# Pool folds ahead of the first own tile's q projection, and new orders in stages 5 to 7 and the tail of a streaming attention block

## The chip, the cores and the metric

One Trainium2 chip, 8 cores, one program on all of them; each core computes 4,096 of the 32,768 rows. The metric is the time in device microseconds (us) of the slowest core.

## The reference

```python
def reference(x, c, norm_g, w_ada, b_ada, w_in, q_norm_g, k_norm_g, rel_bias, w_pool, pool_scale, w_out):
    for l in range(DEPTH):                       # DEPTH = 1; x is (4, 8192, 1024) f32
        shift, scale, gate = jnp.split(c @ w_ada[l] + b_ada[l], 3, axis=-1)
        h = rms_norm(x, norm_g[l]) * (1.0 + scale[:, None, :]) + shift[:, None, :]
        proj = h @ w_in[l]                       # q, k, v, u: 512 columns each, z: 1024
        ...
        q = rms_norm(q by heads of 64, q_norm_g[l]); k = rms_norm(k by heads of 64, k_norm_g[l])
        a_out = chunk_attention(q, k, v, rel_bias[l])      # chunk of 64, itself and 8 chunks to the left
        p_out = multiscale_pool(u, w_pool[l], pool_scale[l])
        y = jnp.concatenate([a_out, p_out], axis=-1) * jax.nn.silu(z)
        x = x + gate[:, None, :] * (y @ w_out[l])
    return x
```

## The kernel before

Each core works through 36 tiles of 128 rows: tiles 0 to 3 are a halo that gives only keys and values (and u of tile 3), tiles 4 to 35 are its own. Stage s projects tile s (q, k, v, u, z), computes scores and attention of tile s-1, and sends an older tile through the output projection; the work of each engine is one fixed list, and semaphores tie the lists together. The matrices of the pool are folded into the weights of u once, in eight pieces (`fold_pool` on TensorE in f32, `cast_u` on ScalarE), while the weights of q and z are still being loaded. The gate row is summed in eight pieces (`gate_sum`) and multiplied into the output weights (`fold_gate`) between the work of stages 5 to 8. Four banks of PSUM go in turn to the projections, the transposes and the pool's `conv`: the next writer of a bank waits until its last reader is done. `SUMS` and `FOLDS` say at which point of which stage the pieces of the gate are done; stage s of the loops is the one with a = s, b = s-1.

Of the kernel before, what the change touches and what calls it, by code (L numbers as in the profile page):

```python
# [16 lines left out]
NHALO = 4  # L17
# [31 lines left out]
BY_PE = (0, 2, 4, 5, 6)  # L49


SUMS = {(NHALO + 1, 8): (0,), (NHALO + 2, 0): (1, 2), (NHALO + 2, 2): (3,), (NHALO + 2, 6): (4, 5), (NHALO + 3, 0): (6,), (NHALO + 3, 2): (7,)}
FOLDS = {(NHALO + 3, 6): (0,), (NHALO + 3, 7): (2, 4), (NHALO + 3, 8): (6,)}


# [6 lines left out]
LAST = NT - 1  # L62
# [27 lines left out]
def build_program():  # L90
# [28 lines left out]
    with ExitStack() as st:  # L119
# [127 lines left out]
        def q_bank(j):  # L247
            return 0 if j >= STEADY else 1
# [14 lines left out]
        def h_bank(j):  # L263
            return 0 if j <= NHALO + 2 else BHT
# [61 lines left out]
        def _(sp):  # L326
# [22 lines left out]
            def load_x(j):  # L349
                if j >= XR:  # L350
                    sp.wait_ge(S["h_set"], j - XR + 1)
                src = xh[j * 128:(j + 1) * 128, :] if j < NHALO else xo[(j - NHALO) * 128:(j - NHALO + 1) * 128, :]
                sp.dma_start(out=xt[j % XR][:], in_=src).then_inc(S["x_in%d" % (j % XR)], 16)
# [44 lines left out]
            sp.dma_start(out=biasT[:].rearrange("p a b -> p (a b)"), in_=biasT_d).then_inc(S["bias_in"], 16)  # L398
            for dst, src in ((Ac0, Ac0_d), (Ap0, Ap0_d), (Ac, Ac_d), (Ap, Ap_d)):
                sp.dma_start(out=dst[:], in_=src).then_inc(S["band_in"], 16)  # L400
            load_x(8)
            sp.wait_ge(S["ng_set"], 1)
            sp.wait_ge(S["z_in0"], 16)
            for m in range(8):
                load_gate(m)
                if m == 3:
                    load_x(9)
            for kc in range(8):
                load_out(kc)
            load_x(10)  # L410
# [73 lines left out]
        def _(pe):  # L484
# [28 lines left out]
            def proj(j, n, b, done, reader, count):  # L513
                take(b)
                for kc in range(8):
                    weights(j, n, kc)
                    m = pe.matmul(bank[b][:, :], lhsT=hT_of(j)[:, kc, :], rhs=Wb[:, n, kc, :], start=(kc == 0), stop=(kc == 7))  # L517
                m.then_inc(S[done], 1)
                held[b] = (reader, count)
# [17 lines left out]
            def turn_q(j):  # L537
                pe.wait_ge(S["qn_set"], no(j))
                take(BQT)
                for hp in range(4):  # L540
                    t = pe.transpose(out=bank_bf[BQT][:, hp * 128:(hp + 1) * 128], in_=qkn[(j % 2) * 2][:, hp * 128:(hp + 1) * 128], identity=ident[:])
                t.then_inc(S["q_turned"], 1)
                held[BQT] = ("qT_set", no(j))
# [235 lines left out]
            fold_pool(2)  # L779
            fold_pool(3)  # L780
            turn_k(NHALO)
            proj(NHALO, 0, q_bank(NHALO), "q_mm", "qn_set", 1)
            fold_pool(4)
            fold_pool(5)
            fold_pool(6)
            fold_pool(7)
            turn_h(NHALO + 1, h_bank(NHALO + 1))
            proj(NHALO - 1, 3, u_bank(NHALO - 1), "u_mm", "u_set", 1)
            turn_q(NHALO)
            proj(NHALO, 3, at("u", NHALO), "u_mm", "u_set", 2)  # L790


            b, a = NHALO, NHALO + 1
            scores(b, 0)
            pe.wait_ge(S["hT_set"], a + 1)
            proj(a, 0, q_bank(a), "q_mm", "qn_set", no(a))
            proj(a, 1, k_bank(a), "k_mm", "kn_set", a + 1)
            scores(b, 1)
            proj(a, 2, at("v", a), "v_mm", "v_set", no(a))
            pv(b, 0)  # L800
# [34 lines left out]
            scores(b, 4)  # L835
            pv(b, 2)
            proj(a, 4, z_bank(a, 0), "z0_mm", "z0_set", no(a))
            conv(b)
            pv(b, 3)
            proj_zT(a, z_bank(a, 1))  # L840
            conv(a)
            pv(b, 4)

# [67 lines left out]
            for s in range(STEADY, LAST + 1):  # L911
# [21 lines left out]
                scores(b, 4)  # L933
                proj(a, 4, z_bank(a, 0), "z0_mm", "z0_set", no(a))
                proj_zT(a, z_bank(a, 1))
            conv(LAST)
            scores(LAST, 0)
            scores(LAST, 1)
            for u in range(NU):
                pv(LAST - 1, u)  # L940
            outp(LAST - 2, 0)
            scores(LAST, 2)
            scores(LAST, 3)
# [18 lines left out]
        def _(act):  # L962
# [136 lines left out]
            cast_u(2)  # L1099
            cast_u(3)  # L1100
            copy_kT(NHALO)
            square_q(NHALO)
            cast_u(4)
            cast_u(5)
            cast_u(6)
            cast_u(7)
            copy_hT(NHALO + 1)
            copy_u(NHALO - 1)
            copy_qT(NHALO)
            stats(NHALO + 2)  # L1110
            copy_u(NHALO)
            for s in range(NHALO + 1, STEADY):
                a, b, c, nxt = stages(s)
                expo(b, 0)
                square_q(a)
                square_k(a)
                if c is not None and not by_dma(c):
                    copy_yT(c)
                expo(b, 1)
                copy_v(a)  # L1120
                copy_u(a)
                if s + 2 < NT:
                    stats(s + 2)
                expo(b, 2)
                if s == NHALO + 2:
                    tanh_z(b, 0)
                if s == NHALO + 3:
                    gate_half(0)
                if not by_dma(a):
                    copy_qT(a)  # L1130
                expo(b, 3)
                if s == NHALO + 2:
                    tanh_z(b, 1)
                if s == NHALO + 3:
                    gate_half(1)
                if not by_dma(a):
                    copy_kT(a)
                if nxt is not None and not by_dma(nxt):
                    copy_hT(nxt)
                expo(b, 4)  # L1140
                j = gated(s)[-1]
                tanh_z(j, 0)
                tanh_z(j, 1)
            for s in range(STEADY, LAST + 1):
                a, b, c, nxt = stages(s)
# [23 lines left out]
        def _(dve):  # L1169
# [180 lines left out]
            shift_h(NHALO + 1)  # L1350
            sum_q(NHALO)
            norm_q(NHALO)

            def set_up(s, k):
                for kc in SUMS.get((s, k), ()):
# [5 lines left out]
            for s in range(NHALO + 1, STEADY):  # L1361
                a, b, c, nxt = stages(s)
                outs = emitted(s)
                for j in gated(s - 1)[-1:]:
                    gate_z(j, 1)
                if c is not None:
                    y_att(c)
                for j in gated(s - 1)[-1:]:
                    y_pool(j)
                if a is not None:  # L1370
                    sum_q(a)
                if nxt is not None:
                    scale_h(nxt)
                set_up(s, 0)
                if a is not None:
                    sum_k(a)
                    norm_q(a)
                set_up(s, 1)
                if nxt is not None and nxt not in ON_POOL:
                    shift_h(nxt)  # L1380
                set_up(s, 2)
                if b is not None:
                    if b == NHALO:
                        dve.wait_ge(S["bias_in"], 16)
                    add_bias(b, 2)
                set_up(s, 3)
                if a is not None:
                    norm_k(a)
                set_up(s, 4)
                if s == NHALO + 2:  # L1390
                    gate_z(b, 0)
                set_up(s, 5)
                if a is not None and NSLOT <= a < NSLOT + NHALO:
                    dve.wait_ge(S["pv_mm"], unit(a - 2, 4))
                    dve.memset(Vaug[:, a % NSLOT, :, 64:65], 1.0).then_inc(S["vone_set"], 1)
                if b is not None:
                    add_bias(b, 3)
                set_up(s, 6)
                if outs:
                    residual(outs[0], 0)  # L1400
                if a is not None and by_dma(a):
                    scale_qT(a)
                if b is not None:
                    add_bias(b, 4)
                if s == NHALO + 2:
                    gate_z(b, 1)
                    y_pool(b)
                if outs:
                    residual(outs[0], 1)
                set_up(s, 7)  # L1410
                gate_z(gated(s)[-1], 0)
                for j in outs[1:]:
                    residual(j, 0)
                    residual(j, 1)
                set_up(s, 8)
            for s in range(STEADY, LAST + 1):
# [19 lines left out]
                add_bias(b, 4)  # L1436
                gate_z(a, 0)
            gate_z(LAST, 1)
            y_pool(LAST)
            y_att(LAST - 1)  # L1440
            residual(LAST - 2, 0)
            add_bias(LAST, 2)
            add_bias(LAST, 3)
# [10 lines left out]
        def _(pool):  # L1454
# [83 lines left out]
            load_weights(5, ("z_in2", "z_in3"))  # L1538
            q_rstd(NHALO)
            x_rstd(NHALO + 2)  # L1540
            for s in range(NHALO + 1, STEADY):
                a, b, c, nxt = stages(s)
                if b is not None:
                    corner(b, 0)
                if a is not None:
                    q_rstd(a)
                if b is not None:
                    corner(b, 1)
                if a is not None:
                    k_rstd(a)  # L1550
                set_up(s, 2)
                if nxt in ON_POOL:
                    shift_h(nxt)
                if s + 2 < NT:
                    x_rstd(s + 2)
                set_up(s, 3)
                for j in emitted(s):
                    store(j)
# [94 lines left out]
```

## Time and profile before

| | before |
|---|---|
| time, median of 3 | 653.0 us (652.58 to 655.29) |
| profiled execution | 654.86 us |
| span of the slowest core in it | 653.3 us (all cores 647.8 to 653.3) |
| PE busy | 611.3 us (94%) |
| DVE busy | 468.5 us (72%) |
| ACT busy | 364.3 us (56%) |
| POOL busy | 235.4 us (36%) |
| chain that ended last | PE 77%, DMA 9%, issue 4%, DVE 4%, POOL 2%, ACT 2% |
| L1238 DVE, one `add_bias` | 1217 ns |
| L1224 DVE, one `gate_z` | 687 ns |
| L1475 POOL, one power for q's norm | 2393 ns |
| L533 PE, `proj_zT`, 32 matmuls | 1.79 us in the chain |

PE is the matmul engine, PEld its weight loads, DVE VectorE, ACT ScalarE, POOL GpSimd. Busy time is a share of the span, and waits are put down to the engine and line that ended them. The chain is followed back from the last instruction.

```profile
## 2 busy tenths in 40 slices
PE   5769799878999999999999999999999999999997
PEld 2224645543555555555555555555555555555553
DVE  3565337786677777778777777787777777778675
ACT  0225477673456565566555566565555566565563
POOL 3025353278333333333333333333333333333320
PEclk9889899997999999999999999999999999999999
```

Each digit is a slice of 16.3 us, as the busy share in tenths; PEclk is the granted clock in tenths. Stages 5 to 7 are slices 5 to 9.

### The profile page before, as it was taken

What the parts mean: (1) busy time and instruction counts of PE and PEld (TensorE: products, weight loads), DVE (VectorE), ACT (ScalarE), POOL (GpSimd) and SP (SyncE); (2) the same over time, 40 slices, a digit from 0 to 9 for tenths busy, and PEclk for the clock granted to TensorE, in tenths of its full rate; (3) what the DMA queues carried; (4) which work ended last, traced back from release to release, by engine and by line L of the source; (5) the groups of instructions that cost most, each with busy time, mean ns of one, the idle gap of its engine ahead of it and who ended that gap; (6) DMA issues with size and microseconds to landing.
All of it is one profiled execution on the core that took longest, in us unless ns stands there. A gap on an engine that the chain in (4) does not pass through costs nothing.

```text
span 653.3 us, 17456 instructions; the slowest of 8 cores (647.8 to 653.3 us)
## 1 busy us (share of the span) xinstructions
PE 611.3 (94%) x5861; PEld 349.2 (53%) x5960; DVE 468.5 (72%) x625; ACT 364.3 (56%) x662; POOL 235.4 (36%) x261
## 2 busy tenths in 40 slices
PE   5769799878999999999999999999999999999997
PEld 2224645543555555555555555555555555555553
DVE  3565337786677777778777777787777777778675
ACT  0225477673456565566555566565555566565563
POOL 3025353278333333333333333333333333333320
PEclk9889899997999999999999999999999999999999
DMA  8999997475655555655445565545545555333432
GB/s 246 310 208 273 206 259 242 131 178 137 155 130 138 138 138 121 136 131 122 122 117 156 109 137 138 138 130 138 137 131 138 135 134 138 99 99 105 107 122 98
DMA packets 97309, 98.44 MB, mean 151 GB/s; under 512 B 77508, under 2 KB 78020, under 8 KB 97096
## 3 DMA queue, kind: packets, MB, share of 16 engines
q1 hardware_dynamic: 91608, 76.89, 47.3%
q0 software_dynamic: 5616, 20.45, 11.0%
q8 instruction: 50, 0.82, 0.5%
q14 instruction: 35, 0.29, 0.2%
HBM read 67.69 MB, written 16.78 MB: 129 GB/s over the span
## 4 chain that ended last, share of the span: by engine, by line
PE 77%; DMA 9%; issue 4%; DVE 4%; POOL 2%; ACT 2%; SPq 1%; DVEq 0%; ACTq 0%; POOLq 0%
PE bank L517 31%; PE bank L671 16%; PE bank L533 8%; PE Sc L524 6%; PE O L644 6%; DMA sb_Wb<-w_in 4%; PE Sc L616 3%; PE bank L616 2%; DMA sb_shared<-w_ada 2%; DMA sb_shared<-w_uT 2%; DMA sb_xr<-norm_g 1%; PE bank L570 1%; DVE sb_shared L1238 1%; POOL sb_rq L1475 1%; ACT sb_shared L1045 1%
## 5 line engine op out<-in xcount | busy, mean ns | idle before, releaser
L517 PE MATMUL bank<-sb_Wb,sb_hT 128*128 128x512 bf16 x1055 | 253.9, 384 | 12.4 <-DMA sb_Wb<-w_in 4.4
L517 PEld LDWEIGHTS bank<-sb_Wb,sb_hT 128*128 128x128 bf16 x1096 | 101.4, 98 | 122.9 <-issue 16.5
L1048 ACT ACTIVATE sb_shared<-sb_shared 128x1024 bf16<-128x1024 f32 x96 | 102.6, 1069 | 63.8 <-DVE sb_shared L1238 63.3
L1475 POOL TENSOR_TENSOR sb_rq<-sb_ssq,sb_mhalf 128x8 f32<-128x8 f32 x32 | 76.6, 2393 | 170.0 <-DVE sb_ssq L1187 170.0
L671 PE MATMUL bank<-sb_Wob,sb_late 128*128 128x512 bf16 x466 | 110.8, 379 | 3.0 <-ACT sb_ub L995 0.5
L1224 DVE SCALAR_TENSOR_TENSOR sb_shared<-sb_shared,bank 128x512 f32<-128x512 f32 x64 | 44.0, 687 | 49.9 <-ACT sb_shared L1023 49.9
L671 PEld LDWEIGHTS bank<-sb_Wob,sb_late 128*128 128x128 bf16 x496 | 45.8, 97 | 54.9 <-issue 2.2
L1272 DVE TENSOR_TENSOR sb_xr<-bank,sb_xr 128x512 f32<-128x512 f32 x64 | 44.3, 692 | 38.8 <-PE bank L671 36.1
L1481 POOL TENSOR_TENSOR sb_rq<-sb_ssq,sb_mhalf 128x8 f32<-128x8 f32 x36 | 61.0, 1694 | 14.3 <-DVE sb_ssq L1193 13.4
L1238 DVE TENSOR_TENSOR sb_shared<-bank,sb_biasT 128x1024 f32<-128x1024 f32 x53 | 64.5, 1217 | 0.4 <-PE bank L616 0.3
L533 PEld LDWEIGHTS bank<-sb_hT,sb_Wb 128*128 128x128 bf16 x1024 | 59.5, 98 | 6.5
L533 PE MATMUL bank<-sb_hT,sb_Wb 128*128 128x128 bf16 x1024 | 62.4, 219 | 0.0
L1045 ACT ACTIVATE sb_shared<-Sc,sb_bcol 128x256 bf16<-128x256 f32 x148 | 57.9, 480 | 4.2 <-PE Sc L616 3.0
L1486 POOL MEMSET sb_shared<- 64x256 bf16 x64 | 19.6, 306 | 108.7 <-ACT sb_shared L1045 108.7
L644 PEld LDWEIGHTS O<-sb_Vaug,sb_shared 128*128 128x128 bf16 x1280 | 49.2, 98 | 16.6 <-issue 1.8
L1238 DVE TENSOR_TENSOR sb_shared<-Sc,sb_biasT 128x1024 f32<-128x1024 f32 x43 | 52.3, 1217 | 6.6 <-PE Sc L616 6.5
L644 PE MATMUL O<-sb_Vaug,sb_shared 128*128 128x65 bf16 x1280 | 53.5, 193 | 1.3 <-ACT sb_shared L1048 1.1
L1173 DVE SCALAR_TENSOR_TENSOR sb_xt<-sb_xt,sb_rstd,sb_gs 128x1024 f32<-128x1024 f32 x36 | 45.9, 1278 | 1.7 <-POOL sb_rstd L1462 1.7
L985 ACT ACTIVATE sb_Vaug<-Sc 128x512 bf16<-128x512 f32 x26 | 15.5, 597 | 56.2 <-PE Sc L524 56.2
L524 PE MATMUL Sc<-sb_Wb,sb_hT 128*128 128x512 bf16 x183 | 43.7, 378 | 1.8
L1201 DVE TENSOR_TENSOR sb_qkn<-bank,sb_rq 128x512 bf16<-128x512 f32 x32 | 22.1, 691 | 28.8 <-POOL sb_rq L1475 28.8
L1045 ACT ACTIVATE sb_shared<-O,sb_bcol 128x256 bf16<-128x256 f32 x104 | 41.5, 514 | 0.0
(108 smaller groups left out, 754.4 us busy)
## 6 DMA issues: line engine op xcount, KB each, us to landing
sb_xt<-xo SPq DMA_DIRECT2D x32, 512.0 KB, 5.9
sb_xr<-xo SPq DMA_DIRECT2D x32, 512.0 KB, 6.2
out<-sb_xr POOLq DMA_DIRECT2D x29, 512.0 KB, 6.8
sb_shared<-w_ada SPq DMA_DIRECT2D x17, 512.0 KB, 11.4
sb_Wb<-w_in POOLq DMA_DIRECT2D x10, 512.0 KB, 13.1
sb_xt<-xh SPq DMA_DIRECT2D x4, 512.0 KB, 14.2
sb_shared<-w_uT SPq DMA_DIRECT2D x4, 512.0 KB, 10.2
sb_Wob<-w_ada SPq DMA_DIRECT2D x4, 512.0 KB, 19.2
```

The lines of the kernel that those rows point to most:

```text
L517: m = pe.matmul(bank[b][:, :], lhsT=hT_of(j)[:, kc, :], rhs=Wb[:, n, kc, :], start=(kc == 0), stop=(kc == 7))
L524: m = pe.matmul(v_out(j), lhsT=hT_of(j)[:, kc, :], rhs=Wb[:, 2, kc, :], start=(kc == 0), stop=(kc == 7))
L533: m = pe.matmul(bank[b][:, c * 128:(c + 1) * 128], lhsT=Wb[:, 5, kc, c * 128:(c + 1) * 128], rhs=hT[j % 3][:, kc, :], start=(kc == 0), sto ...
L644: m = pe.matmul(O[:, par, hh * 128:hh * 128 + 65], lhsT=p_of(j, u)[:, k * 128:(k + 1) * 128], rhs=Vaug[:, slot, 2 * hh + par, 0:65], start ...
L671: m = pe.matmul(bank[b][:, :], lhsT=yT[j % NYT][:, kc * 128:(kc + 1) * 128], rhs=Wob[:, kc, n * 512:(n + 1) * 512], start=(kc == 0), stop= ...
L1045: e = act.activation(out=p_of(j, u)[:, par * 512 + i * 256:par * 512 + (i + 1) * 256], in_=score_bank(j, u, par)[:, i * 256:(i + 1) * 256] ...
L1048: act.activation(out=p_of(j, u), in_=sbb[(biased(j, u) - 1) % 2], func=AF.Exp).then_inc(S["p_set"], 1)
L1173: dve.scalar_tensor_tensor(out=xt[j % XR][:], in0=xt[j % XR][:], scalar=r, in1=gs_row[:], op0=ALU.mult, op1=ALU.mult).then_inc(S["h_scaled ...
L1238: dve.tensor_tensor(out=sbb[(n - 1) % 2], in0=score_pair(j, u), in1=biasT[:, u - 2, :], op=ALU.add).then_inc(S["s_biased"], 1)
L1272: dve.tensor_tensor(out=xs, in0=bank[b][:, :], in1=xs, op=ALU.add).then_inc(S["out_set"], 1)
L1475: pool.tensor_tensor(out=rq[0][:], in0=ssq[0][:], in1=mhalf[:], op=ALU.pow).then_inc(S["q_r"], 1)
L1481: pool.tensor_tensor(out=rq[kbuf(j)][:], in0=ssq[kbuf(j)][:], in1=mhalf[:], op=ALU.pow).then_inc(S["k_r"], 1)
```

## The change

On TensorE all eight `fold_pool` run ahead of tile 4's q; tile 5's k runs ahead of tile 4's first scores (and `turn_q` of tile 4 behind it); in stage 6 `conv(5)` moves behind `proj_zT(6)`, and in the tail `conv(LAST)` moves behind the PV products of tile 34. ScalarE, VectorE and GpSimd get their lists in the matching order: `square_k`, `sum_k` and `k_rstd` of tile 5 stand ahead of the loop. Three pieces of the gate's sum, `gate_z(5, 0)` and `y_pool(5)` move later on VectorE, `tanh_z(7, 0)` goes ahead of one `expo`, `y_att(34)` ahead of `y_pool(35)`. Two loads of x stand later in the queue of SyncE. No work is added or removed.

```diff
--- before.py
+++ after.py
@@ -49,7 +49,7 @@
 BY_PE = (0, 2, 4, 5, 6)
 
 
-SUMS = {(NHALO + 1, 8): (0,), (NHALO + 2, 0): (1, 2), (NHALO + 2, 2): (3,), (NHALO + 2, 6): (4, 5), (NHALO + 3, 0): (6,), (NHALO + 3, 2): (7,)}
+SUMS = {(NHALO + 1, 8): (0,), (NHALO + 2, 0): (1, 2), (NHALO + 2, 5): (3,), (NHALO + 2, 6): (4,), (NHALO + 2, 7): (5,), (NHALO + 3, 0): (6,), (NHALO + 3, 2): (7,)}
 FOLDS = {(NHALO + 3, 6): (0,), (NHALO + 3, 7): (2, 4), (NHALO + 3, 8): (6,)}
 
 
@@ -398,13 +398,13 @@
             sp.dma_start(out=biasT[:].rearrange("p a b -> p (a b)"), in_=biasT_d).then_inc(S["bias_in"], 16)
             for dst, src in ((Ac0, Ac0_d), (Ap0, Ap0_d), (Ac, Ac_d), (Ap, Ap_d)):
                 sp.dma_start(out=dst[:], in_=src).then_inc(S["band_in"], 16)
-            load_x(8)
             sp.wait_ge(S["ng_set"], 1)
             sp.wait_ge(S["z_in0"], 16)
             for m in range(8):
                 load_gate(m)
                 if m == 3:
-                    load_x(9)
+                    load_x(8)
+            load_x(9)
             for kc in range(8):
                 load_out(kc)
             load_x(10)
@@ -779,22 +779,22 @@
             fold_pool(2)
             fold_pool(3)
             turn_k(NHALO)
-            proj(NHALO, 0, q_bank(NHALO), "q_mm", "qn_set", 1)
             fold_pool(4)
             fold_pool(5)
             fold_pool(6)
             fold_pool(7)
+            proj(NHALO, 0, q_bank(NHALO), "q_mm", "qn_set", 1)
             turn_h(NHALO + 1, h_bank(NHALO + 1))
             proj(NHALO - 1, 3, u_bank(NHALO - 1), "u_mm", "u_set", 1)
-            turn_q(NHALO)
             proj(NHALO, 3, at("u", NHALO), "u_mm", "u_set", 2)
 
 
             b, a = NHALO, NHALO + 1
+            pe.wait_ge(S["hT_set"], a + 1)
+            proj(a, 1, k_bank(a), "k_mm", "kn_set", a + 1)
+            turn_q(b)
             scores(b, 0)
-            pe.wait_ge(S["hT_set"], a + 1)
             proj(a, 0, q_bank(a), "q_mm", "qn_set", no(a))
-            proj(a, 1, k_bank(a), "k_mm", "kn_set", a + 1)
             scores(b, 1)
             proj(a, 2, at("v", a), "v_mm", "v_set", no(a))
             pv(b, 0)
@@ -835,9 +835,9 @@
             scores(b, 4)
             pv(b, 2)
             proj(a, 4, z_bank(a, 0), "z0_mm", "z0_set", no(a))
-            conv(b)
             pv(b, 3)
             proj_zT(a, z_bank(a, 1))
+            conv(b)
             conv(a)
             pv(b, 4)
 
@@ -933,11 +933,11 @@
                 scores(b, 4)
                 proj(a, 4, z_bank(a, 0), "z0_mm", "z0_set", no(a))
                 proj_zT(a, z_bank(a, 1))
-            conv(LAST)
             scores(LAST, 0)
             scores(LAST, 1)
             for u in range(NU):
                 pv(LAST - 1, u)
+            conv(LAST)
             outp(LAST - 2, 0)
             scores(LAST, 2)
             scores(LAST, 3)
@@ -1099,21 +1099,23 @@
             cast_u(2)
             cast_u(3)
             copy_kT(NHALO)
-            square_q(NHALO)
             cast_u(4)
             cast_u(5)
             cast_u(6)
             cast_u(7)
+            square_q(NHALO)
             copy_hT(NHALO + 1)
             copy_u(NHALO - 1)
+            copy_u(NHALO)
+            stats(NHALO + 2)
+            square_k(NHALO + 1)
             copy_qT(NHALO)
-            stats(NHALO + 2)
-            copy_u(NHALO)
             for s in range(NHALO + 1, STEADY):
                 a, b, c, nxt = stages(s)
                 expo(b, 0)
                 square_q(a)
-                square_k(a)
+                if a > NHALO + 1:
+                    square_k(a)
                 if c is not None and not by_dma(c):
                     copy_yT(c)
                 expo(b, 1)
@@ -1137,9 +1139,13 @@
                     copy_kT(a)
                 if nxt is not None and not by_dma(nxt):
                     copy_hT(nxt)
-                expo(b, 4)
                 j = gated(s)[-1]
-                tanh_z(j, 0)
+                if s == NHALO + 3:
+                    tanh_z(j, 0)
+                    expo(b, 4)
+                else:
+                    expo(b, 4)
+                    tanh_z(j, 0)
                 tanh_z(j, 1)
             for s in range(STEADY, LAST + 1):
                 a, b, c, nxt = stages(s)
@@ -1350,6 +1356,7 @@
             shift_h(NHALO + 1)
             sum_q(NHALO)
             norm_q(NHALO)
+            sum_k(NHALO + 1)
 
             def set_up(s, k):
                 for kc in SUMS.get((s, k), ()):
@@ -1373,7 +1380,8 @@
                     scale_h(nxt)
                 set_up(s, 0)
                 if a is not None:
-                    sum_k(a)
+                    if a > NHALO + 1:
+                        sum_k(a)
                     norm_q(a)
                 set_up(s, 1)
                 if nxt is not None and nxt not in ON_POOL:
@@ -1387,14 +1395,14 @@
                 if a is not None:
                     norm_k(a)
                 set_up(s, 4)
-                if s == NHALO + 2:
-                    gate_z(b, 0)
-                set_up(s, 5)
                 if a is not None and NSLOT <= a < NSLOT + NHALO:
                     dve.wait_ge(S["pv_mm"], unit(a - 2, 4))
                     dve.memset(Vaug[:, a % NSLOT, :, 64:65], 1.0).then_inc(S["vone_set"], 1)
                 if b is not None:
                     add_bias(b, 3)
+                set_up(s, 5)
+                if s == NHALO + 2:
+                    gate_z(b, 0)
                 set_up(s, 6)
                 if outs:
                     residual(outs[0], 0)
@@ -1404,11 +1412,12 @@
                     add_bias(b, 4)
                 if s == NHALO + 2:
                     gate_z(b, 1)
-                    y_pool(b)
                 if outs:
                     residual(outs[0], 1)
                 set_up(s, 7)
                 gate_z(gated(s)[-1], 0)
+                if s == NHALO + 2:
+                    y_pool(b)
                 for j in outs[1:]:
                     residual(j, 0)
                     residual(j, 1)
@@ -1436,8 +1445,8 @@
                 add_bias(b, 4)
                 gate_z(a, 0)
             gate_z(LAST, 1)
+            y_att(LAST - 1)
             y_pool(LAST)
-            y_att(LAST - 1)
             residual(LAST - 2, 0)
             add_bias(LAST, 2)
             add_bias(LAST, 3)
@@ -1538,6 +1547,7 @@
             load_weights(5, ("z_in2", "z_in3"))
             q_rstd(NHALO)
             x_rstd(NHALO + 2)
+            k_rstd(NHALO + 1)
             for s in range(NHALO + 1, STEADY):
                 a, b, c, nxt = stages(s)
                 if b is not None:
@@ -1546,7 +1556,7 @@
                     q_rstd(a)
                 if b is not None:
                     corner(b, 1)
-                if a is not None:
+                if a is not None and a > NHALO + 1:
                     k_rstd(a)
                 set_up(s, 2)
                 if nxt in ON_POOL:
```

## Rows read from the trace of the kernel before

**Rows 1.** Timeline, slowest core: start us, us, engine, line, operation, tiles, [idle before].

```profile
77.02 5.11 PE L712 MATMUL O<-sb_shared 128*128 128x128 f32 x32
...
86.98 1.58 ACT L1045 ACTIVATE sb_shared<-Sc,sb_bcol 128x256 bf16<-128x256 f32 x4
```

**Rows 2.** Waits of PE, 66 to 134 us: total, times, longest.

```profile
PE bank L517 <- DMA sb_Wb<-w_in: 2.9, 2, 1.5
PE bank L570 <- DVE sb_shared L1224: 1.7, 1, 1.7
PE Sc L616 <- DVE sb_shared L1238: 1.5, 2, 0.9
PE bank L500 <- POOL sb_hb L1467: 1.0, 1, 1.0
```

**Rows 3.** Timeline again: VectorE in stage 6, TensorE in the tail.

```profile
118.42 2.66 DVE L1278 SCALAR_TENSOR_TENSOR sb_gate<-sb_xr,sb_c,sb_gate 128x1024 f32<-128x1024 f32 x2
...
633.36 0.22 PE L570 MATMUL bank<-sb_Ac,sb_ub 128*128 128x128 bf16 x1 [0.59 <-DVE sb_shared L1224]
```

## The prediction

> TensorE bounds this kernel: from 213 us on it is busy 16.8 of every 17.0 us. So what matters is how much of its idle time ahead of that the change removes; it then comes off the end one for one, as no work is added.
>
> Front. TensorE waits 2.9 us for q's weights, in two pieces [rows 2], and runs four folds of 5.1 us right behind them [rows 1]. With those folds first, the weights have landed when q starts, so the 2.9 us go. Part is given back: q now ends later, its turn and copy stand directly before the first scores, and I put 1.2 us on that; and only q's projection (1.9 us) is left between the first two scores, whose exponentials take 1.6 us plus hand-over [rows 1], another 0.4 us. GpSimd has tile 5's k power behind it early, so the 1.0 us wait for the shifted h [rows 2] shrinks by about 0.5. Net 1.8 us.
>
> Stage 6. The two waits of scores for the bias (1.5 us) and conv's for the gated z (1.7 us) should go [rows 2]: the gate's pieces leave their place ahead of the bias, and 2 us of projection come ahead of conv. But tile 7's transpose needs bank 2, which the later gate_z(5, 0) frees: behind the scores VectorE now does 1.2 + 1.3 + 0.7 us [rows 3] against 2.1 us on TensorE, a new wait of 1.1 us. Net 2.1 us.
>
> The start of stage 8 waits for gate_z(7, 0) behind the weight folds, which keep their place: no gain. In the tail conv's wait of 0.59 us [rows 3] goes, say 0.5.
>
> Sum: 1.8 + 2.1 + 0.5 = 4.4 us, less 0.2 for hand-overs: 653.0 - 4.2 = 648.8 us.
>
> Strongest way to the other side: the earlier TensorE meets VectorE's full list in stages 6 and 7 and the loads of gate and output weights, so that all but the tail's gain and 1 us is waited away before the folds and the clock drops longer at stage 8, and it ends unchanged at 653.5 us.
>
> I predict 648.8 us, with 646.9 to 651.0 as the range; faster by over 0.5% (below 649.7) 0.68, within 0.5% 0.29, slower 0.03.

## The result and the profile after

The change made the kernel a little faster, by less than was forecast.

| | before | after |
|---|---|---|
| time, median | 654.87 us (15 runs) | 650.91 us (649.82 to 652.51, 15 runs) |
| ratio after to before | | 0.9961, 95% interval 0.9946 to 0.9976 |
| span of the slowest core, profiled | 653.3 us | 650.0 us |
| spans of all cores | 647.8 to 653.3 us | 645.9 to 650.0 us |
| profiled execution | 654.86 us | 651.54 us |

The median of before here holds some disturbed executions, which the ratio leaves out; the ratio is the figure to use. It stands for 2.5 us less (1.6 to 3.5), where 4.2 us were forecast.

TensorE's waits after the change, on core 3, from the folds to the middle of stage 7 (what waited, for whom, us in total, times, longest):

```profile
PE O L644 <- POOL sb_shared L1495: 1.9, 1, 1.9
PE Sc L616 <- ACT sb_qT L1016: 1.4, 1, 1.4
PE bank L500 <- DVE sb_shared L1230: 1.4, 1, 1.4
PE Sc L616 <- DVE sb_shared L1244: 1.3, 2, 0.8
```

Against [rows 2] the weights' 2.9 us, conv's 1.7 us and the transposed h's 1.0 us for GpSimd are gone. New are the first line, the PV products of tile 4 that wait for GpSimd to clear a corner; the second, the first scores that wait for q's copy; and the third, stage 6's transpose that waits for `gate_z(5, 0)`. The fourth line is no longer stage 6's: 0.79 us of it is a new wait for the bias ahead of tile 4's fifth scores, and the rest one in stage 7.

The stages are compared on one scale: the time from the second pair of folds to the first scores of tile 5 (the front and stage 5), worked out for each core from the starts in its timeline, and then stage by stage. The second pair of folds is the start of `fold_pool(2)`, the third of the eight; up to there TensorE's order is the same in both kernels.

| stretch | before | after |
|---|---|---|
| second pair of folds to tile 5's first scores, cores 0 to 7 | 33.49, 34.38, 30.68, 30.78, 30.05, 30.20, 31.31, 34.10 us | 33.49, 32.01, 32.00, 31.99, 31.99, 33.08, 34.78, 32.00 us |
| its mean and its largest | 31.9, 34.4 us | 32.7, 34.8 us |
| waits for q's weights in it, cores 0 to 7 | 2.94, 3.71, 1.54, 1.83, 0.82, 1.24, 2.41, 3.37 us | 0, 0, 0, 0, 0, 0, 0.96, 0 us |
| tile 5's to tile 6's first scores (stage 6), core 0 | 22.79 us | 20.64 us |
| tile 6's to tile 7's (stage 7), core 0 | 18.26 us | 18.26 us |
| last tile's `proj_zT` to TensorE's last matmul | 19.21 to 19.26 us | 18.47 to 18.48 us |

The rows of core 0 on which this rests, TensorE before:

```profile
69.71 2.02 PE L712 MATMUL O<-sb_shared 128*128 128x128 f32 x16 [0.58 <-ACT sb_Wb L1067]
...
73.47 0.81 PE L517 MATMUL bank<-sb_Wb,sb_hT 128*128 128x512 bf16 x3 [1.51 <-DMA sb_Wb<-w_in]
75.71 1.51 PE L517 MATMUL bank<-sb_Wb,sb_hT 128*128 128x512 bf16 x4 [1.43 <-DMA sb_Wb<-w_in]
...
103.20 0.40 PE L616 MATMUL Sc<-sb_qT,sb_kT 64*128 64x128 bf16 x8
...
125.99 0.40 PE L616 MATMUL Sc<-sb_qT,sb_kT 64*128 64x128 bf16 x8
...
630.82 1.95 PE L533 MATMUL bank<-sb_hT,sb_Wb 128*128 128x128 bf16 x32
...
647.13 2.94 PE L694 MATMUL bank<-sb_Wob,sb_late 128*128 128x512 bf16 x11
```

and after:

```profile
68.14 2.02 PE L712 MATMUL O<-sb_shared 128*128 128x128 f32 x16 [0.58 <-ACT sb_Wb L1067]
...
70.23 3.97 PE L712 MATMUL O<-sb_shared 128*128 128x128 f32 x32
...
83.13 0.40 PE L616 MATMUL Sc<-sb_qT,sb_kT 64*128 64x128 bf16 x8 [1.35 <-ACT sb_qT L1016]
...
101.63 0.40 PE L616 MATMUL Sc<-sb_qT,sb_kT 64*128 64x128 bf16 x8
...
122.27 0.40 PE L616 MATMUL Sc<-sb_qT,sb_kT 64*128 64x128 bf16 x8
...
626.09 1.95 PE L533 MATMUL bank<-sb_hT,sb_Wb 128*128 128x128 bf16 x32
...
641.62 2.94 PE L694 MATMUL bank<-sb_Wob,sb_late 128*128 128x512 bf16 x11
```

So stage 6 gave 2.15 us and the tail 0.77 us. The front gave nothing: five cores lost 1.2 to 3.5 us by it (cores 2 to 6), two gained 2.1 and 2.4 us (cores 7 and 1), and core 0, the one whose rows carried the forecast, stands at 33.49 us in both.

The row with the largest new wait, in the timeline of TensorE on core 0 after the change:

```profile
87.75 0.40 PE L616 MATMUL Sc<-sb_qT,sb_kT 64*128 64x128 bf16 x8
90.06 0.41 PE L644 MATMUL O<-sb_Vaug,sb_shared 128*128 128x65 bf16 x8 [1.91 <-POOL sb_shared L1495]
...
91.35 2.34 PE L517 MATMUL bank<-sb_Wb,sb_hT 128*128 128x512 bf16 x5 [0.22 <-issue]
```

and what GpSimd and ScalarE did meanwhile, on core 3, where the same wait is at 90.14 us:

```profile
86.09 1.56 ACT L1045 ACTIVATE sb_shared<-Sc,sb_bcol 128x256 bf16<-128x256 f32 x4
...
87.27 2.48 POOL L1484 TENSOR_TENSOR sb_rq<-sb_ssq,sb_mhalf 128x8 f32<-128x8 f32 x1 [1.56 <-DVE sb_ssq L1193]
...
89.70 0.30 POOL L1495 MEMSET sb_shared<- 64x256 bf16 x1
```

The block whose corner is cleared was ready at 87.65 us. GpSimd had begun the power for tile 5's q at 87.27 us, 0.4 us before that, and needs 2.48 us for it, so the memset of 0.30 us begins at 89.70 us.

### The profile page after: what moved, and what is told of

Read it like the earlier page. It is cut to its first block, busy times and chain, and to the rows that moved or that the text cites. A ratio compares the mean times of both kernels' runs of the same rounds, so it can differ in the third digit from the quotient of the medians.

```text
span 650.0 us, 17456 instructions; the slowest of 8 cores (645.9 to 650.0 us)
## 1 busy us (share of the span) xinstructions
PE 605.7 (93%) x5861; PEld 346.9 (53%) x5960; DVE 468.0 (72%) x625; ACT 364.7 (56%) x662; POOL 235.9 (36%) x261
## 4 chain that ended last, share of the span: by engine, by line
PE 79%; DMA 9%; issue 4%; DVE 3%; POOL 2%; SPq 2%; ACT 2%; DVEq 0%; ACTq 0%; POOLq 0%
PE bank L517 34%; PE bank L671 16%; PE bank L533 8%; PE Sc L524 6%; PE O L644 6%; DMA sb_Wb<-w_in 4%; PE Sc L616 3%; PE bank L616 2%; DMA sb_shared<-w_ada 2%; DMA sb_shared<-w_uT 2%; DMA sb_xr<-norm_g 1%; PE bank L570 1%; SPq L339 1%; PE O L616 1%; DVE sb_shared L1244 1%
## 5 line engine op out<-in xcount | busy, mean ns | idle before, releaser
L517 PE MATMUL bank<-sb_Wb,sb_hT 128*128 128x512 bf16 x1054 | 251.2, 381 | 10.5 <-DVE sb_shared L1230 3.7
L995 ACT ACTIVATE sb_ub<-bank 128x512 bf16<-128x512 f32 x33 | 19.7, 597 | 40.9 <-PE bank L517 40.9
```

## Experiments

### The front alone

The kernel before with only the front of the change (folds, tile 5's k, and the lists that belong to them):

```diff
+            fold_pool(4)
...
+            fold_pool(7)
             proj(NHALO, 0, q_bank(NHALO), "q_mm", "qn_set", 1)
-            fold_pool(4)
...
-            fold_pool(7)
...
-            scores(b, 0)
             pe.wait_ge(S["hT_set"], a + 1)
-            proj(a, 0, q_bank(a), "q_mm", "qn_set", no(a))
             proj(a, 1, k_bank(a), "k_mm", "kn_set", a + 1)
+            turn_q(b)
+            scores(b, 0)
+            proj(a, 0, q_bank(a), "q_mm", "qn_set", no(a))
             scores(b, 1)
```

> Only the front of the change: the eight folds ahead of tile 4's q, tile 5's k ahead of the first scores, with the lists of ScalarE, VectorE and GpSimd that belong to it; stages 6, 7 and the tail as before. Theory A (the front helps only cores that waited long for q's weights, and costs the others 1.3 to 1.9 us by the new wait of the PV products for GpSimd's corner): tile 5's first scores come 32.0 us after the second pair of folds on a core at full clock, whatever the core (before: 30.1 to 34.4 us, by core); the time moves by -1 to +1 us, ratio 0.9985 to 1.0015. Theory B (the front is worth what the forecast gave it on every core): 1.8 us less, ratio 0.997, and stages 6, 7 and the tail gave less than their share.

Measured: 653.92 us against 652.9 us, ratio 1.0011 (0.9992 to 1.0029). Tile 5's first scores came 33.28, 32.00, 33.08, 32.00, 32.00, 33.58, 32.00 and 33.46 us after the second pair of folds. Its waits up to there, core 1:

```profile
PE O L644 <- POOL sb_shared L1490: 1.9, 1, 1.9
PE Sc L616 <- ACT sb_qT L1016: 1.4, 1, 1.4
PE Sc L616 <- DVE sb_shared L1240: 0.8, 1, 0.8
```

The forecast's 1.8 us, ratio 0.997, lie outside the interval. Theory A holds: every core at full clock takes 32.00 us. The other four take 33.08 to 33.58 us, with the same waits, because their granted clock fell behind the 1.91 us.

### The rest alone

The whole change with that front put back as it was before, so stages 6 and 7, the tail, `SUMS` and the two loads of x alone:

```diff
-SUMS = {(NHALO + 1, 8): (0,), (NHALO + 2, 0): (1, 2), (NHALO + 2, 2): (3,), (NHALO + 2, 6): (4, 5), (NHALO + 3, 0): (6,), (NHALO + 3, 2): (7,)}
+SUMS = {(NHALO + 1, 8): (0,), (NHALO + 2, 0): (1, 2), (NHALO + 2, 5): (3,), (NHALO + 2, 6): (4,), (NHALO + 2, 7): (5,), (NHALO + 3, 0): (6,), (NHALO + 3, 2): (7,)}
...
-            conv(b)
             pv(b, 3)
             proj_zT(a, z_bank(a, 1))
+            conv(b)
...
-            conv(LAST)
             scores(LAST, 0)
             scores(LAST, 1)
             for u in range(NU):
                 pv(LAST - 1, u)
+            conv(LAST)
```

> The change without its front: only the new orders of stages 6 and 7 and of the tail, with SUMS and the two loads of x. Theory A: scores of tile 5 to scores of tile 6 take 20.6 us for 22.8 us, the tail gives 0.8 us, together 2.9 us and a ratio of 0.9955, so all of the gain of the whole change (0.9961) or more. Theory B: if the front carried part of the measured gain, this run is slower than the whole change, ratio 0.9975 or more.

Measured: 649.28 us against 652.9 us, ratio 0.9947 (0.9927 to 0.9968), on the same chip as the front alone. Stage 6 took 20.63 us on core 7, the tail 18.47 us. This kernel also shows the old front with the weights there in time. Its waits up to 100 us on core 7:

```profile
PE bank L500 <- POOL sb_hb L1472: 1.0, 1, 1.0
PE O L712 <- ACT sb_Wb L1067: 0.6, 1, 0.6
PE bank L517 <- ACT sb_qT L1016: 0.3, 1, 0.3
PE O L644 <- POOL sb_shared L1491: 0.2, 1, 0.2
```

Its TensorE rows there:

```profile
70.68 2.02 PE L712 MATMUL O<-sb_shared 128*128 128x128 f32 x16 [0.58 <-ACT sb_Wb L1067]
...
82.46 0.40 PE L616 MATMUL Sc<-sb_qT,sb_kT 64*128 64x128 bf16 x8
...
99.48 0.40 PE L616 MATMUL Sc<-sb_qT,sb_kT 64*128 64x128 bf16 x8
```

With no wait for the weights tile 5's first scores come 28.80 us after the second pair of folds, 3.2 us before the new front's 32.00 us; with 2.97 us of waits (core 2) they come at 33.51 us. The old front is better or worse than the new one by how late a core's weights are. The interval overlaps that of the whole change, so that it beats the whole change is not shown; that it carries all of the gain is. What the two later loads of x do by themselves was not run. In the kernel before, the first of them is issued 0.1 to 2.2 us after the last wait for q's weights has ended, on every core, so a core's own load of x did not cause its waits. In the profile of this run the waits for q's weights are 0 to 2.97 us, 0.95 us in the mean, for 2.23 us before; whether that is chance or comes of the later loads is not shown.

### The corner first

The whole change, with one order on GpSimd changed in stage 5:

```diff
                     corner(b, 0)
+                if s == NHALO + 1:
+                    corner(b, 1)
                 if a is not None:
                     q_rstd(a)
-                if b is not None:
+                if b is not None and s > NHALO + 1:
                     corner(b, 1)
```

> The whole change, but in stage 5 GpSimd clears the corner of tile 4's second block ahead of the power for tile 5's q, and not behind it. Theory 1 (the order on GpSimd is what costs 1.9 us): the PV products no longer wait, and tile 5's first scores come 30.1 to 30.3 us after the second pair of folds for 32.0 us. Theory 2 (the chain power of q, norm of q, then the bias on VectorE, ends last, and the wait for the corner only stands in front of it): the power starts 0.8 us later, tile 4's fourth scores wait for it instead, and tile 5's first scores come at 32.0 to 32.5 us, no gain.

Measured, one execution: 650.33 us. TensorE's rows in its timeline on core 1:

```profile
89.26 0.41 PE L644 MATMUL O<-sb_Vaug,sb_shared 128*128 128x65 bf16 x8
89.51 1.89 PE L517 MATMUL bank<-sb_Wb,sb_hT 128*128 128x512 bf16 x8
91.82 0.38 PE L541 MATMUL bank<-sb_ident,sb_qkn 128*128 128x128 bf16 x4 [0.43 <-DVE sb_qkn L1207]
92.85 0.40 PE L616 MATMUL Sc<-sb_qT,sb_kT 64*128 64x128 bf16 x8 [0.64 <-DVE sb_shared L1244]
```

The 1.91 us are gone, and 0.43 and 0.64 us of them come back as waits for q's norm and the bias, so tile 4's fourth scores come 23.59 us after the second pair of folds for 24.21 us. Tile 5's first scores come at 30.61 us on five cores and 30.71 us on one. That is 1.4 us earlier: theory 1 for the greater part, with a share for theory 2, and neither number exactly. On the other two cores they come at 32.29 us, because the clock fell there too, later and behind shorter waits (core 1; us, busy time and count of each engine, granted clock, share and rate of DMA):

```profile
92.00:94.00 2.00, 1.05 (x20) 0.76 (x18) 1.95 (x3) 2.00 (x5) 1.60 (x3) 1.00 0.97 351
94.00:96.00 2.00, 1.49 (x25) 1.04 (x22) 1.07 (x2) 1.98 (x4) 0.29 (x1) 0.79 0.98 346
96.00:98.00 2.00, 2.00 (x6) 0.76 (x5) 0.73 (x1) 2.00 (x3) 0.00 (x0) 0.50 0.97 313
```

Between 91.4 and 94.9 us core 1 waited four times, 0.43, 0.64, 0.30 and 0.51 us.

### The corner and the bias

As before it, and VectorE adds the first bias ahead of q's norm, with the fourth scores ahead of q's transpose:

```diff
+                    if s == NHALO + 1:
+                        dve.wait_ge(S["bias_in"], 16)
+                        add_bias(b, 2)
                     norm_q(a)
...
-            turn_q(a)
             scores(b, 3)
+            turn_q(a)
             turn_k(a)
```

> As corner_first, and besides in stage 5 VectorE adds the first bias ahead of the norm of q, and TensorE runs the fourth scores ahead of q's transpose. Theory 1: nothing beyond corner_first. Theory 2 (the chain through q's power and norm holds back the bias and the scores): here the fourth scores come free of it, 1 to 2 us earlier than the 24.2 us after the second pair of folds, and tile 5's first scores come at 30.5 to 31.5 us for 32.0 us.

Measured, one execution: 649.05 us. The fourth scores came at 22.05 to 22.10 us on all cores, tile 5's first at 30.07 to 30.11 us, 1.9 us before those of the whole change. So the norm and the bias behind q's power did hold the rest back, a little more than theory 2 allowed for; the earlier bias and the earlier fourth scores were not tried apart. What stays, on core 1:

```profile
PE Sc L616 <- ACT sb_qT L1016: 1.4, 1, 1.4
PE O L712 <- ACT sb_Wb L1067: 0.6, 1, 0.6
PE bank L500 <- POOL sb_hb L1477: 0.5, 1, 0.5
```

Even so the front is 1.3 us behind the old one with its weights in time (28.80 us), about the 1.4 us that tile 4's first scores wait for q's copy. The single times of these two runs lie within or just below the range of the whole change and decide nothing; the starts in the trace do, and they say nothing of the whole time.

## Why the forecast missed, and where the gain came from

**The outcome.** The whole change took 0.9961 of the time before (0.9946 to 0.9976), about 2.5 us less; 4.2 us less, 648.8 us, were forecast, with faster by over 0.5% as the likely case; the median of 650.91 us lies at the upper edge of the range of 646.9 to 651.0 us, and the change is under 0.5%. All of the gain comes from the part outside the front, by the trace from the new orders of stage 6 (2.15 us) and of the tail (0.77 us): with these, the two later loads of x and the old front the kernel took 0.9947 (0.9927 to 0.9968). The new front, the folds ahead of q and tile 5's k ahead of the first scores, alone took 1.0011 (0.9992 to 1.0029), so no time was won there.

**The step that failed: the front, forecast at 1.8 us.** The forecast took 2.9 us of waiting for q's weights away and set 1.1 us against it: 1.2 us for q's turn and copy, 0.4 us for exponentials, less 0.5 us won on a wait for GpSimd's shifted h. The stretch that shows it runs from the start of the third of the eight folds to tile 5's first scores. The step failed in two ways, and a fall of the clock came on top.

First, it was priced on cores that gain most. The trace of before gives a wait for q's weights of 2.94 us on core 0, 3.71 and 3.37 us on cores 1 and 7, and 0.82 to 2.41 us on the five others. Where the weights came in time (a core of the kernel with the old front and only the other orders changed), the old front took 28.80 us; before, cores took 30.05 to 34.38 us, by how late the weights were. So each core gains a different sum from folding first: 1.25 us on core 4, and 4.69 us on core 0, more than its wait, in the main because its last four folds then ran at a lower clock, 5.11 us for 3.92 us. But the price of the new order is paid by all: at full clock every core takes 32.00 us with the new front. The cores with the longest spans before, 653.3, 652.2 and 651.3 us, were the three with the longest waits; after the change they are core 6 with 650.0 and core 2 with 649.5 us, two that had lost by it.

The Trainium skill, "Trainium Kernel Development and Optimization", section "Key Constraints", says that DMAs issued from several engines' queues all run on the same 16 DMA engines and interleave. The trace agrees that they were full while the weights were awaited: from 71 to 77 us on core 1 their share was 1.00 to 1.08 at 172 to 176 GB/s. Why a core's weights come early or late in one run isn't shown.

Second, the price was 3.2 us at full clock (32.00 for 28.80 us), not 1.1 us, above all because a wait on GpSimd was not seen. Expected were 1.2 us for q's copy ahead of tile 4's first scores (a wait of 1.35 us was measured, and tile 4's second scores come 1.5 us later) and 0.4 us for the exponentials (none measured). Not expected was this: with k done earlier, tile 4's second scores and exponentials come sooner after tile 5's q, so their block, of which GpSimd has to clear one corner, is ready just after GpSimd has begun the power for that q, a single operation of 2.48 us. The memset of the corner, 0.30 us, stands behind that in the list, and the PV products wait 1.91 us for it (0.23 us before), which is the other 1.7 us. The wait for the shifted h went whole, 1.0 us and not 0.5 us, but new waits of 0.79 us for the bias ahead of tile 4's fifth scores and 0.19 us for its exponentials took its place, so nothing was won there. Putting the memset ahead of the power took the wait for GpSimd away, and tile 5's first scores came 1.4 us earlier; putting the first bias ahead of q's norm as well made it 1.9 us. The forecast had moved GpSimd's work on k ahead, and looked only at what that frees behind it. The page "TensorE: Matmul & The Clock Gate" of the Trainium skill, section "Architectural detail: the array is 16× 32×32, not 1× 128×128", says that GpSimd is a strict FIFO within each of its Q7 cores. The trace agrees, with the block ready for its memset at 87.65 us and the memset run at 89.70 us, behind the power.

**The clock after that wait.** The wait of 1.91 us stands on all eight cores after the change, and on all eight with the new front alone; on three of the first eight and four of the second the granted clock fell behind it. Which cores fall is not explained. Two cores after the change, in windows (us, busy time and count of each engine, granted clock, share and rate of DMA), first core 0:

```profile
88.00:90.00 2.00, 0.15 (x6) 0.00 (x0) 0.40 (x2) 0.27 (x1) 2.00 (x3) 1.00 0.96 184
90.00:92.00 2.00, 1.72 (x12) 0.95 (x14) 2.00 (x3) 0.00 (x0) 2.00 (x1) 0.64 0.99 297
92.00:94.00 2.00, 2.00 (x8) 0.82 (x6) 0.19 (x1) 0.22 (x1) 0.23 (x1) 0.51 0.96 333
94.00:96.00 2.00, 1.21 (x22) 0.90 (x20) 1.22 (x1) 2.00 (x4) 0.22 (x1) 1.00 1.01 354
```

and core 6:

```profile
92.00:94.00 2.00, 1.29 (x11) 0.77 (x13) 1.81 (x3) 0.00 (x0) 2.00 (x3) 0.72 1.00 321
94.00:96.00 2.00, 2.00 (x5) 0.70 (x5) 0.61 (x2) 0.00 (x0) 0.66 (x1) 0.50 1.05 359
```

TensorE is nearly idle from 88 to 90 us on core 0, and then runs at 0.51, that is 1.2 GHz for 2.4 GHz, until about 94 us. Such cores take 33.1 to 33.6 us for 32.0 us, so 1.1 to 1.6 us are lost. Core 6, which also waited 0.96 us for its weights and so was 1.1 us late before this, took 34.78 us and was the slowest; with the new front alone the slowest core was again one whose clock fell, at 33.58 us. On core 0, where both fronts take 33.49 us, the 4.69 us gained went to 3.20 us of price and 1.49 us of clock. Without the fall it would have gained 1.5 us, near the 1.8 us forecast by luck, as both terms were put too low (2.9 us for 4.69 us, 1.1 us for 3.20 us); and core 1, whose clock held, gained 2.4 us. The Trainium skill, "TensorE: Matmul & The Clock Gate", section "Part 1: The HAM clock gate (the "warmup" mystery)", names the same two levels, the lower one for an idle engine; these rows agree. The clock fell without a wait that long too: with the memset moved and no wait from 90 to 95 us above 0.64 us, the clock still fell on two of eight cores, and cost 1.7 us. With the memset and the bias moved, no core lost its clock in this stretch, in the one execution seen. The old front has the same loss elsewhere: on the cores with the longest waits for the weights the last four folds took 4.68 to 5.11 us for 3.92 us at full clock.

**The steps that held.** Stage 6 was forecast at 2.1 us and gave 2.15 us: the two waits for the bias and conv's for the gated z are gone (3.2 us), and the new wait of the transpose for `gate_z(5, 0)`, forecast at 1.1 us, is 1.35 us. These make 1.9 us. Taken from start to start of the matmuls around each wait, the old waits cost 0.92, 0.71 and 1.89 us and the new one 1.37 us, which makes the 2.15 us: a wait costs a little more than its idle time, since neighbours that run on overlap. The tail was forecast at 0.5 us, and the stretch from the last z projection to TensorE's end shrank by 0.77 us, from 19.25 to 18.48 us: conv's wait of 0.59 us is gone, and the exponentials of the last tile, which waited for the PV products behind conv, start 3.0 us after that projection's start for 4.0 us. Stage 7 stayed at 18.26 us, and on core 0 the wait of 2.25 us behind the weight folds in stage 8 stayed too, as forecast. That TensorE bounds the kernel from there on held: from tile 7's first scores to the last z projection six cores before and seven after take 485.1 to 485.6 us, the other three 486.5 to 486.7 us, so what was won before stage 8 reached the end.

**The sum again.** Stage 6 and the tail make 2.9 us; with their new orders and the old front the kernel was 3.5 us faster by its ratio (2.1 to 4.8). The front's mean over the cores is 0.8 us longer in the two profiles, which leaves 2.1 us; 2.5 us (1.6 to 3.5) were measured.

## What to carry to other kernels

Before a wait is priced, read it on every core: a wait for a transfer that is 3.7 us on one core and 0.8 us on another is worth only what the last core keeps after the others, which pay the price of the change too, have become the last. When work is moved ahead on one engine, look through each in-order list that it feeds for a short operation that now falls due just after a long one has begun, and price it at the long one's duration. Running each half of a change that acts in two places by itself tells which half carries the gain.

## What the runs showed of the hardware

Behind a wait of 1.91 us of TensorE in an otherwise busy stretch the granted clock fell to half for about 3 us in 3 of 8 and 4 of 8 cores of two executions, while a wait of 1.35 us seven microseconds earlier was followed by no fall on any. Four waits of 0.30 to 0.64 us, one soon after the other, were followed by a fall on 2 of 8 cores of a third execution. A fall cost 1.1 to 1.7 us. The time from one fixed point to another on cores that wait for no transfer repeats to 0.02 us from core to core (31.99 to 32.01 us after the change), so that an effect of a tenth of a microsecond can be read from one trace where the times of whole runs spread over 2.7 us.
